# The sample's matrix memory with one sample, head and quarter of value rows in a partition

## Chip, cores and metric

The kernel runs on one NeuronCore of a Trainium2 chip. The metric is the device time of one execution in microseconds; the median of three runs of the kernel before is 1096.04.

## What is computed

One step of a one-layer decoder over 256 prompt rows and 8 sample rows (one new token each), all in float32. Attention heads and mLSTM heads stand side by side; then come an output projection, a norm, and a PEER mixer that gathers 16 experts for each row and each of 8 heads. The part that changes is the sample's mLSTM memory: for each of 8 samples b and 4 heads h a matrix C of 128 value rows (v) by 128 key columns (k):

```
C_new = wc[b, h] * C + ws[b, h] * v[b, h, :, None] * k[b, h, None, :]
num   = C_new @ q                       # one number for each value row
h     = num / max(|n_new . q|, exp(-m))
mixed = [attn * beta_attn, sigmoid(o) * h * beta_mlstm] @ w_out
```

C_new is an output (2 MB), and num goes into the sample rows of the output projection.

## The kernel before

Each engine has a list of instructions of its own, written out by hand in `build`; the lists meet only in semaphores. `E.op(ins, name)` raises a semaphore, `E.wait(name)` waits for its next unseen raise, and `step` is an operation followed by a wait for itself.

**Stages.** The adaptive-norm matrix (`w_ada`) and the input projection (`w_in`) come in blocks of 2 MB; beside them the sample attention reads its key pages. Then the prompt attention and the two chunks (c = 0, 1) of the prompt's mLSTM run. From the prompt attention on, PE also consumes the value pages of the sample attention, in 32 groups of four pages of 256 KB (below a "page", 0 to 31, is such a group of about 1 MB). `values(n)` takes the next n of them with four matmuls each and raises `kv_used`; it is put by hand between other matmuls. SP loads the pages (L464) into a ring of four places: page x is issued when page x - 4 is consumed. Other loads stand between them in SP's list (L470 to L492): two blocks of `w_out`, the write of the modulation rows to DRAM (`mods`, L482), their broadcast loads (`GV`, L486) and the norm's gains.

**The memory.** The state lies with v in partitions and (b, h, k) in columns, two tiles `CS` of 128 x 2048, loaded by POOL's queue in runs of 512 bytes. k and q are needed as rows that are the same in all partitions, so PE multiplies a one-hot column with `W2` (`kq_rows`: one pair of 512-column matmuls a sample, k and q, in two row groups) into two banks. DVE goes over the samples (L1818 to L1825): C times wc, k times v's column (`evT`), their sum, times q, a reduction into `numS`. wc comes to all partitions by a matmul with ones, `evT` by four transposes. The pairs 2 to 7 stand between the matmuls of the output projection's first tile (`smem_and_values`), each after a wait for `kq_used`.

**After the second chunk** (`chunk_done`) PE does the small matmuls of the memory, the transposes of the prompt's state (`state_T`), and the transposes of the mixed rows of both prompt tiles (`mix_T`); ACT copies and stores the prompt's state and copies each tile's transposes to `HT`. A matmul (L846) clears the bank of the second 16 pages ahead of page 16. After the transposes come two pages, two more, and the output projection `y_rows(t, j)` of prompt tile t and column block j. DVE norms tile 0, then tile 1 with the sample attention's last steps between: `last_values` (L1719) needs all 32 pages, `sample_rows` needs PE's gate matmul over `VO` (L2050) and the memory's numbers, which PE turns back to rows out of `numS` (L1042). After tile 1, DVE does the top-k of the first query group, and POOL starts the gathers.

**The gathers.** 264 gathers of `expert_u` and 256 of `expert_v`, of 128 rows of 4 KB each, fill the rest of the span.

## Time and profile before

| | us |
|---|---|
| runs | 1095.98, 1096.04, 1099.24 |
| profiled execution, time | 1098.61 |
| profiled execution, span | 1096.7 |
| PE busy, matmuls | 859.5 |
| DVE busy | 750.3 |
| POOL busy | 634.4 |
| ACT busy | 101.8 |

The span runs from the first to the last instruction of the trace. Busy time is a sum over stages with different limits; what a change in one stage is worth is read from the waits of that stage. One float32 matmul is two MATMUL instructions in the trace, a transpose is one. Times in the rows below count from the span's start.

### The profile page before, as it was taken

To read this page: it belongs to the slowest core of one execution; us is meant where nothing else is said; L and a number is where in the kernel's file an instruction comes from. 1 tells how busy PE (TensorE), PEld (TensorE's weight loads), DVE (VectorE), ACT (ScalarE), POOL (GpSimd) and SP (SyncE) were. 2 spreads that over 40 slices of the span, in tenths; PEclk is the share of its full clock that TensorE was granted. 3 is DMA by queue.
4 is the path that set the end of the run, shared out by engine and by line. 5 is a ranking of instruction groups with operands and counts; after the bars stand their busy time and mean duration, and the time that the engine had idled before them with its cause. 6 is when DMAs were issued, how large, how long until landed. Compare 5 with 4: busy or idle time off the path is not lost.

```text
span 1096.7 us, 10252 instructions
## 1 busy us (share of the span) xinstructions
PE 859.5 (78%) x3071; PEld 319.0 (29%) x3071; DVE 750.3 (68%) x1708; ACT 101.8 (9%) x324; POOL 634.4 (58%) x608
## 2 busy tenths in 40 slices
PE   2799995587799986988887877778767777777776
PEld 0475644144332473322322111111111111111111
DVE  2358789544567898776676777676876677677654
ACT  0111111371010121000001000000100000000000
POOL 0035556941000056777777777777777777777772
PEclk8899996689779987999998999999999999999998
DMA  9979999689999999999999999999999999999995
GB/s 318 387 253 371 386 393 383 253 321 355 321 329 359 311 327 407 409 410 409 409 410 409 409 409 409 409 409 410 409 411 410 409 410 408 405 409 409 405 403 199
DMA packets 142684, 413.21 MB, mean 377 GB/s; under 512 B 14931, under 2 KB 24056, under 8 KB 139532
## 3 DMA queue, kind: packets, MB, share of 16 engines
q0 software_dynamic: 76608, 278.97, 64.2%
q1 hardware_dynamic: 50900, 110.13, 27.8%
q10 hardware_dynamic: 15122, 23.47, 6.1%
q8 instruction: 24, 0.39, 0.1%
q14 instruction: 30, 0.25, 0.1%
HBM read 406.18 MB, written 6.37 MB: 376 GB/s over the span
## 4 chain that ended last, share of the span: by engine, by line
DMA 38%; POOL 20%; PE 15%; DVE 10%; issue 9%; SPq 6%; ACT 2%; ACTq 0%; POOLq 0%; DVEq 0%; PEldq 0%
DMA ring<-in_expert_v,vidx 19%; POOL ring L593 17%; DMA ring<-in_expert_u,idx 9%; PE bank L661 7%; PE bank L664 6%; DMA ring<-in_cache_k 6%; SPq L464 4%; DMA ring<-in_w_ada 3%; DVE ring L1946 2%; SPq L459 2%; DVE ra L1599 1%; POOL ht L559 1%; DMA ring<-in_cache_v 1%; PE bank L672 1%; POOL mod L557 1%
## 5 line engine op out<-in xcount | busy, mean ns | idle before, releaser
L664 PE MATMUL bank<-ring,mix 128*32 128x512 f32 (+1 forms) x1088 | 461.7, 605 | 124.1 <-DMA ring<-in_expert_v,vidx 115.8
L1946 DVE CUSTOM_DVE_ANT_0 ring<-ring,bank 128x1024 f32<-128x1024 f32 x256 | 311.4, 1217 | 161.8 <-DMA ring<-in_expert_u,idx 160.4
L593 POOL DMA_INDIRECT ring<-in_expert_u,idx x264 | 253.4, 960 | 104.4 <-issue 68.6
L593 POOL DMA_INDIRECT ring<-in_expert_v,vidx x256 | 244.7, 956 | 81.2 <-issue 57.9
L664 PEld LDWEIGHTS bank<-ring,mix 128*32 128x32 f32 (+1 forms) x1088 | 89.1, 110 | 461.0 <-DMA ring<-in_expert_v,vidx 283.1
L549 POOL TENSOR_TENSOR ra<-ra 128x1024 f32<-128x1024 f32 x32 | 75.0, 2346 | 88.5 <-DVE ra L1599 88.5
L1599 DVE TENSOR_TENSOR ra<-ring,bank 128x2048 f32<-128x2048 f32 x32 | 73.1, 2287 | 35.4 <-PE bank L661 19.9
L661 PE MATMUL bank<-ht,ring 128*128 128x264 f32 (+2 forms) x512 | 93.2, 344 | 5.2 <-DVE w L1589 2.6
L537 POOL TENSOR_TENSOR small<-small 128x1 f32<-128x1 f32 (+1 forms) x9 | 7.5, 837 | 148.3 <-DVE small L1850 121.8
L661 PEld LDWEIGHTS bank<-ht,ring 128*128 128x128 f32 x512 | 81.5, 199 | 17.4 <-issue 7.6
L661 PE MATMUL bank<-ring,ht 128*128 128x512 f32 (+1 forms) x240 | 81.8, 599 | 1.9 <-ACT ht L1428 0.8
L661 PEld LDWEIGHTS bank<-ring,ht 128*128 128x128 f32 (+1 forms) x240 | 31.8, 163 | 48.0 <-issue 46.9
L661 PE MATMUL bank<-ring,small 128*9 128x512 f32 x192 | 32.3, 797 | 16.4 <-DMA ring<-in_w_ada 16.0
L664 PE MATMUL bank<-ring,lt 128*8 128x512 f32 x256 | 34.7, 645 | 11.5 <-DMA ring<-in_cache_v 11.0
L1611 DVE TENSOR_REDUCE w<-ra 128x32 f32<-128x1024 f32 x32 | 38.8, 1214 | 2.7 <-POOL ra L549 1.5
L672 PE MATMUL bank<-cst,mix 128*128 128x128 f32 (+1 forms) x40 | 10.1, 349 | 24.9 <-DVE mix L1982 24.2
L1482 ACT ACTIVATE small<-small 128x16 f32<-128x16 f32 (+1 forms) x17 | 3.7, 215 | 269.1 <-DVE small L1963 269.1
L661 PE MATMUL bank<-ht,mod 128*128 128x264 f32 x96 | 23.5, 395 | 0.0
L1946 DVE DVE_READ_ACCUMULATOR2_ANT small<- 128x1 f32 x264 | 21.7, 82 | 0.0
L1444 ACT ACTIVATE small<-small 128x16 f32<-128x16 f32 x17 | 5.3, 309 | 167.5 <-DVE small L1903 167.5
L661 PEld LDWEIGHTS bank<-ht,mod 128*128 128x128 f32 x96 | 17.6, 190 | 9.3 <-issue 6.7
L1276 ACT ACTIVATE r<-bank 128x264 f32<-128x264 f32 (+1 forms) x22 | 9.8, 447 | 96.9 <-PE bank L661 96.9
(334 smaller groups left out, 753.7 us busy)
## 6 DMA issues: line engine op xcount, KB each, us to landing
ring<-in_cache_k SPq DMA_DIRECT2D x128, 256.0 KB, 8.4
ring<-in_cache_v SPq DMA_DIRECT2D x128, 256.0 KB, 5.7
ring<-in_w_ada SPq DMA_DIRECT2D x10, 2048.0 KB, 10.5
ring<-in_w_in ACTq DMA_DIRECT2D x5, 2048.0 KB, 14.8
ring<-in_expert_u,idx POOLq DMA_INDIRECT x264, 13.0
ring<-in_w_in SPq DMA_DIRECT2D x2, 2048.0 KB, 20.5
ring<-in_w_ada ACTq DMA_DIRECT2D x2, 2048.0 KB, 10.7
ring<-in_w_out SPq DMA_DIRECT2D x2, 2048.0 KB, 12.5
```

Of the source, the lines that this page charges most:

```text
L459: pages = [q.value_load(ptab[0:1, e:e + 1]) for e in entries]
L464: q.dma_start(ring_t[:, 8192 + at:8192 + at + N], rows[bass.ds(page, 1), :, :].rearrange("g r n -> (g r) n")).then_inc(sems(f"kv{x % 4}"), 16)
L549: E.op(g.tensor_tensor(part[:, :, 0:AD // 2], part[:, :, 0:AD // 2], part[:, :, AD // 2:], ALU.add), "kp_folded")
L557: step(g.tensor_tensor(TAP[:, :, 0:SEQ - sh], QKT[:, 8:16, 0:SEQ - sh], cwv[:, :, j:j + 1].broadcast_to([P, 8, SEQ - sh]), ALU.mult))
L559: step(g.tensor_tensor(QK[:, :, sh:SEQ], QK[:, :, sh:SEQ], TAP[:, :, 0:SEQ - sh], ALU.add))
L593: nc.gpsimd.indirect_dma_start(ring_t[:, to:to + DM], None, table, bass.IndirectOffsetOnAxis(index[:, at:at + 1], 0)).then_inc(sems(f"{rin ...
L661: return nc.tensor.matmul(out, lhsT, rhs, start=start, stop=stop)
L664: return nc.tensor.matmul(out, lhsT, rhs, start=False, stop=False, skip_group_check=True)
L672: return nc.tensor.transpose(out, in_, cst[0:rows, C_EYE:C_EYE + rows])
L1599: E.op(v.tensor_tensor(KP[x % 2].rearrange("p (g n) -> p g n", g=4), pages, bank[4 + b % 2][:].unsqueeze(1).broadcast_to([P, 4, AW]), ALU. ...
L1611: E.op(v.tensor_reduce(LK[b % 2][:, x % 4 * 32:(x % 4 + 1) * 32], KP[x % 2].rearrange("p (x d) -> p x d", d=AD)[:, :, 0:AD // 2], AX, ALU. ...
L1946: E.op(v.tensor_tensor_reduce(out=u, in0=u, in1=h2, scale=1.0, scalar=0.0, op0=ALU.mult, op1=ALU.add, accum_out=w[:, k:k + 1]), "u_slot_free")
```

## The change

The state's layout changes: partition (b, h, x) now holds the value rows 32x to 32x + 31 of sample b and head h, 4096 columns (32 value rows by 128 keys). That is contiguous in DRAM, 16 KB a partition, loaded and stored in two halves of 8 KB. wc is then one number in each partition, k and q are one row of 128, and a value row's factor is one of 32 columns.

- PE spreads k and q once: eight matmuls with a new 0/1 matrix in the constants (968 columns become 1256), on the heads' rows of `KQN`. wc comes by one matmul with `KQW` (8 x 128) as weights and one column moving; v's factors by 16 matmuls with 8 x 128 weights and 32 columns moving, summed in one bank. All of them stand between `chunk_done` of the second chunk and `state_T`.
- All `kq_rows` with their waits and banks are gone, and four matmuls of kqn_T with ACT's copy of their result, and two memsets of `W2`.
- DVE does eight steps of four operations over 512 columns.
- `numS` is turned back by 16 matmuls with every 16th column of the unit matrix as weights, in place of four transposes.
- Between the projection's matmuls stand only pages, single ones: 16 and 17 after `mix_T(1)`, 18 and 19 next, 20 to 22 in tile 0, 23 to 27 in tile 1, 28 to 31 after it.
- SP: the mods write goes ahead of pages 18 and 19, to after the first `w_out` block; the GV loads from after pages 22 and 23 to after 18, 19 and the second `w_out` block; the gains from after pages 24 and 25 to after 22 and 23.

```diff
+    spread = np.zeros((P, 2 * SPREAD))
+    for b in range(NB):
+        spread[b, 16 * b + 15] = 1.0
+        spread[b, SPREAD + 16 * b + 12:SPREAD + 16 * b + 16] = 1.0
...
-                if c == 9:
+                if c == 8:
                     q.wait_ge(sems("ada_out"), 12)
                     q.dma_start(mods[:, 2 * DM:], MOD[0:NB + 1, 2 * DM:]).then_inc(sems("mods_out"), 16)
-                elif c == 11:
+                elif c == 9:
                     q.wait_ge(sems("mods_out"), 16)
                     for v, n in enumerate((2, 4, 3)):
                         load(GV[:, v * DM:(v + 1) * DM], mods[NB:NB + 1, n * DM:(n + 1) * DM].partition_broadcast(P), "ln1_in")
-                elif c == 12:
+                elif c == 11:
                     q.wait_ge(sems("state_T_out"), 1)
...
+                q.dma_start(CS[e], A["state_C"].rearrange("o b h (x v) k -> (o b h x) (v k)", x=4)[:, 2048 * e:2048 * (e + 1)]
+                            ).then_inc(sems("cs_in"), 16)
...
-                        tr(bank[5 + k // 4][0:NB, (k % 4) * P:(k % 4 + 1) * P], YS[:, (k + 4) % 8, :])
-                    for k in range(4):
-                        m = mm(bank[6][32:32 + NB, k * P:(k + 1) * P], YS[:, k, :], eye)
+                        m = tr(bank[5 + k // 4][0:NB, (k % 4) * P:(k % 4 + 1) * P], YS[:, (k + 4) % 8, :])
                     E.op(m, "kqn_T")
...
                 E.wait("chunk_done")
+            spread = lambda at: cst[0:NB, C_SPR + at:C_SPR + at + P]
+            for e in range(2):
+                for h in range(MH):
+                    mm(bank[5][:, P * (1 + e):P * (2 + e)], spread(SPREAD + 12 - 4 * h), KQN[:, e * N + h * P:e * N + (h + 1) * P],
+                       start=(h == 0), stop=(h == MH - 1))
             E.wait("smem_in")
-            E.op(mm(bank[5][:, 0:32], ones8, KQW), "smem_mm")
+            E.op(mm(bank[5][:, 0:1], KQW, cst[0:NB, C_UPTO + NB - 1:C_UPTO + NB]), "smem_mm")
             E.wait("smem_in")
-            for h in range(MH):
-                m = tr(bank[6][:, h * 8:(h + 1) * 8], EV[:, h * P:(h + 1) * P])
+            for y in range(16):
+                m = mm(bank[6][:, 0:32], spread(15 - y), EV[:, 32 * y:32 * (y + 1)], start=(y == 0), stop=(y == 15))
             E.op(m, "smem_mm")
...
             mix_T(0, 0)
-            E.wait("ev_out")
-            E.wait("pool_zero")
-            kq_rows(0)
             E.wait("mixT_out")
             mix_T(1, 0)
             values()
             E.wait("state_T_out")
             E.wait("mixT_out")
-            kq_rows(1)
             values()
...
+                    if k in ks:
+                        values(1)
...
-            for j in range(2):
-                block_in(BO + j)
-                m = y_rows(0, j, smem_and_values(j))
-            E.op(m, "y_mm")
+            block_in(BO)
+            y_rows(0, 0, page_at(4))
+            block_in(BO + 1)
+            E.op(y_rows(0, 1, page_at(0, 4)), "y_mm")
...
-            E.wait("kq_used", 2)
-            y_rows(1, 0, page_at(5))
-            E.op(y_rows(1, 1, page_at(0)), "y_mm")
+            y_rows(1, 0, page_at(0, 3, 6))
+            E.op(y_rows(1, 1, page_at(2, 5)), "y_mm")
             values(4)
             h2_T(0)
             E.wait("smem_ready")
-            for h in range(MH):
-                m = tr(bank[5][0:NB, h * P:(h + 1) * P], numS[:, h * 8:(h + 1) * 8])
+            for y in range(16):
+                m = mm(bank[5][0:NB, 32 * y:32 * (y + 1)], cst[:, C_EYE + y:C_EYE + P:16], numS)
             E.op(m, "smem_mm")
...
-            for b in range(NB):
-                C = CS[b // 4][:, b % 4, :, :]
-                E.wait("kq_rows")
-                E.op(v.tensor_tensor(C, C, wcB[:, 4 * b:4 * b + 4].unsqueeze(2).broadcast_to([P, MH, P]), ALU.mult))
-                step(v.tensor_tensor(T4, four(bank[KQ_BANKS[b % 2][0]][:]), evT[:, b:b + 25:8].unsqueeze(2).broadcast_to([P, MH, P]), ALU.mult))
-                step(v.tensor_tensor(C, C, T4, ALU.add))
-                step(v.tensor_tensor(T4, C, four(bank[KQ_BANKS[b % 2][1]][:]), ALU.mult), "kq_used")
-                step(v.tensor_reduce(numS[:, b:b + 25:8], T4, AX, ALU.add))
+            k_row, q_row = (bank[5][:, P * (1 + e):P * (2 + e)].unsqueeze(1).broadcast_to([P, 4, P]) for e in range(2))
+            T4f = R1[:, 16 * R:16 * R + N]
+            for i in range(8):
+                C = CS[i // 4][:, i % 4 * N:(i % 4 + 1) * N]
+                step(v.tensor_tensor(T4, k_row, evT[:, 4 * i:4 * i + 4].unsqueeze(2).broadcast_to([P, 4, P]), ALU.mult))
+                step(v.scalar_tensor_tensor(C, C, wcB, T4f, ALU.mult, ALU.add))
+                step(v.tensor_tensor(T4, four(C), q_row, ALU.mult))
+                step(v.tensor_reduce(numS[:, 4 * i:4 * i + 4], T4, AX, ALU.add))
             q.sem_inc(sems("smem_ready"), 1)
```

## Rows read from the trace of the kernel before

**Rows 1.** The page: GB/s in 40 slices, and the issue of value pages (KB each, us to landing)
```profile
GB/s 318 387 253 371 386 393 383 253 321 355 321 329 359 311 327 407 409 410 409 409 410 409 409 409 409 409 409 410 409 411 410 409 410 408 405 409 409 405 403 199
...
ring<-in_cache_v SPq DMA_DIRECT2D x128, 256.0 KB, 5.7
```

**Rows 2.** The chain that ended last, 255 to 400 us: start us, us, what
```profile
301.09 1.66 PE bank L672 x9
...
304.74 2.19 ACT ht L1428 x8
...
308.94 2.00 PE bank L846 x2
...
363.16 1.30 DVE mix L1840 x2
```

**Rows 3.** Timeline of SP, 215 to 400 us: start, us, engine, line, operation, tiles
```profile
300.60 4.75 SPq L482 DMA_DIRECT2D mods<-mod  x1
312.97 6.00 SPq L464 DMA_DIRECT2D ring<-in_cache_v  x8
...
326.01 1.52 SPq L428 DMA_DIRECT2D mod<-mods  x3
...
338.55 19.53 SPq L464 DMA_DIRECT2D ring<-in_cache_v  x24
```

**Rows 4.** Timeline of PE, 250 to 385 us; in brackets idle time before and releaser
```profile
256.53 0.71 PE L661 MATMUL bank<-cst,w 128*8 128x128 f32 x5
...
294.26 2.03 PE L661 MATMUL bank<-ra 128*128 128x1 f32 x16
...
300.46 0.63 PE L661 MATMUL bank<-r,cst 8*128 8x32 f32 x2 [3.25 <-DVE small L1810]
300.91 0.57 PE L672 MATMUL bank<-cst,sn 8*128 8x8 f32 x4
...
302.53 1.92 PE L672 MATMUL bank<-cst,mix 128*128 128x128 f32 x8
304.38 2.08 PE L661 MATMUL bank<-w,cst 32*128 32x512 f32 x4
...
314.17 1.13 PE L661 MATMUL bank<-w,cst 32*128 32x512 f32 x4
...
343.27 7.99 PE L661 MATMUL bank<-ring,ht 128*128 128x512 f32 x18
```

**Rows 5.** PE in stretches of 1 us: length, busy (instructions), granted clock, DMA share, GB/s
```profile
296.00:297.00 1.00, 1.00 (x11) 0.90 0.87 291
...
305.00:306.00 1.00, 1.00 (x4) 0.50 1.05 387
...
314.00:315.00 1.00, 1.00 (x8) 1.00 0.82 209
```

**Rows 6.** Timeline of DVE, 318 to 372 us
```profile
318.91 0.69 DVE L1821 TENSOR_TENSOR mod<-mod,small 128x512 f32<-128x512 f32 x1
...
340.52 0.69 DVE L1825 TENSOR_REDUCE small<-r 128x4 f32<-128x512 f32 x1
...
367.54 0.69 DVE L1719 TENSOR_TENSOR r<-bank,cst 128x512 f32<-128x512 f32 x1
...
371.75 0.68 DVE L2050 TENSOR_TENSOR mix<-mix,bank 8x512 f32<-8x512 f32 x1
```

**Rows 7.** Timeline of PE, 366 to 376 us
```profile
366.36 1.04 PE L664 MATMUL bank<-ring,lt 128*8 128x512 f32 x8 [0.61 <-DMA ring<-in_cache_v]
...
368.26 0.60 PE L672 MATMUL bank<-cst,small 128*8 128x128 f32 x4
...
369.01 1.88 PE L661 MATMUL bank<-r,cst 128*8 128x512 f32 x4
...
374.77 0.63 PE L672 MATMUL bank<-cst,mix 8*128 8x8 f32 x8
```

**Rows 8.** DMA issues by line, 0 to 36 us: the constants
```profile
cst<-in_consts SPq DMA_DIRECT2D x1, 484.0 KB
```

More of the change, by code:

```diff
@@ L69 @@
 WPITCH = 24 + 32 * PK
+SPREAD = P + 16
 def steps_of(n):
@@ L127, in constants @@
     quarter = np.tile(np.eye(32), (4, 4)) / 4.0
-    cst = np.concatenate([eye, upto, past_t, past_s, head_sum, pick, lower, iota, again, rows_of, own, sel, group, quarter], 1)
+    spread = np.zeros((P, 2 * SPREAD))
+    for b in range(NB):
+        spread[b, 16 * b + 15] = 1.0
+        spread[b, SPREAD + 16 * b + 12:SPREAD + 16 * b + 16] = 1.0
+    cst = np.concatenate([eye, upto, past_t, past_s, head_sum, pick, lower, iota, again, rows_of, own, sel, group, quarter, spread], 1)
     def bucket(d):
@@ L151 @@
 C_QTR = C_GRP + PK
-C_ALL = C_QTR + P
+C_SPR = C_QTR + P
+C_ALL = C_SPR + 2 * SPREAD
 def u_col(s):
@@ L319, in build @@
         st12 = small(12)
-        wcB = small(32)
+        wcB = small(1)
         evT = small(32)
@@ L367, in build @@
         T4 = R1[:, 16 * R:16 * R + N].rearrange("p (h n) -> p h n", h=MH)
-        KQW = R1[0:NB, 16 * R + N:16 * R + N + 32]
+        KQW = R1[0:NB, 16 * R + N:16 * R + N + P]
         VO = R1[:, 16 * R + 2 * N:16 * R + 4 * N].rearrange("p (e n) -> p e n", e=2)
@@ L382, in build @@
         KP = [RA[:, 2048 * (1 + i):2048 * (2 + i)] for i in range(2)]
-        CS = [x.rearrange("p (b h k) -> p b h k", b=4, h=MH) for x in (MOD[:, 0:2048], RA[:, 0:2048])]
+        CS = [MOD[:, 0:2048], RA[:, 0:2048]]
         KQ = 4 * NB
@@ L971, in mix_T @@
                 E.op(m, "tail_mm")
-            def kq_rows(b):
-                if b >= 2:
-                    E.wait("kq_used")
-                for e in range(2):
-                    rows = slice(32 * e, 32 * e + 32)
-                    one_b = cst[rows, C_EYE + 32 * e + b:C_EYE + 32 * e + b + 1].broadcast_to([32, P])
-                    m = mm(bank[KQ_BANKS[b % 2][e]][:], one_b, W2[rows, 0:N])
-                E.op(m, "kq_rows")
             for h in range(MH):
@@ L1005, in y_rows, with page_at @@
                 return m
-            def smem_and_values(j):
+            def page_at(*ks):
                 def between(k):
-                    if k % 2 == 0 and 4 * j + k // 2 + 2 < NB:
-                        kq_rows(4 * j + k // 2 + 2)
-                    if (j, k) in ((0, 3), (0, 7), (1, 4)):
-                        values()
-                return between
-            for j in range(2):
-                block_in(BO + j)
-                m = y_rows(0, j, smem_and_values(j))
-            E.op(m, "y_mm")
+                    if k in ks:
+                        values(1)
+                return between
+            block_in(BO)
+            y_rows(0, 0, page_at(4))
+            block_in(BO + 1)
+            E.op(y_rows(0, 1, page_at(0, 4)), "y_mm")
             def h2_T(t):
@@ L1026, in h2_T @@
                 E.op(m, "tail_mm")
-            def page_at(at):
-                def between(k):
-                    if k == at:
-                        values(1)
-                return between
-            E.wait("kq_used", 2)
-            y_rows(1, 0, page_at(5))
-            E.op(y_rows(1, 1, page_at(0)), "y_mm")
+            y_rows(1, 0, page_at(0, 3, 6))
+            E.op(y_rows(1, 1, page_at(2, 5)), "y_mm")
             values(4)
@@ L1380, in _ @@
                     for e in range(2):
-                        E.op(a.activation(KQN[:, e * N:(e + 1) * N], bank[5 + e][0:NB, :], ACT.Copy))
-                    E.op(a.activation(W2[32:32 + NB, 0:N], bank[6][32:32 + NB, :], ACT.Copy), "kqn_out")
+                        E.op(a.activation(KQN[:, e * N:(e + 1) * N], bank[5 + e][0:NB, :], ACT.Copy), "kqn_out" if e else None)
                     E.wait("sE_args")
@@ L1416, in _ @@
                     for e in range(2):
-                        store(O["C_sample"][:, 4 * e:4 * e + 4].rearrange("o b h v k -> v (o b h) k"),
-                              CS[e].rearrange("p b h k -> p (b h) k"), "cs_stored")
+                        store(O["C_sample"].rearrange("o b h (x v) k -> (o b h x) (v k)", x=4)[:, 2048 * e:2048 * (e + 1)], CS[e], "cs_stored")
                     store(O["n_sample"].rearrange("o b h k -> (o b) h k"), NS.rearrange("b (h k) -> b h k", h=MH))
@@ L1485, in weigh @@
                     if n == 0:
-                        q.wait_ge(sems("pool_zero"), 2)
+                        q.wait_ge(sems("pool_zero"), 1)
                     if n >= 2:
```

13 lines of the change are left out of this document (4 added, 9 removed).

## The prediction

> **What bounds the kernel now.** I read the page's slices first [rows 1]: from the sixteenth slice on, the expert gathers move about 409 GB/s in every slice, and only the slices before, among them the eleventh to fourteenth (274 to 384 us), move 311 to 359. So the end is the time at which the gathers can start, plus a stage that this change doesn't touch. The gathers wait for the index of the first query group, that for DVE's norms of both prompt tiles and for all value pages. Second, the chain of waits between 255 and 400 us [rows 2] shows how it gets there: after the last mLSTM chunk PE does the small memory matmuls, ACT the state store and the mix copies, PE the second mix transpose, the clearing matmul and a page; then SP takes over, later PE, and DVE starts the second tile's norm at 363.16. Third, SP's own timeline [rows 3]: its mods write ends at 305.35, it waits for the page that PE consumes at 312.97, and then issues without any wait until 358.08, 12 pages in 45.1 us. Fourth, PE's and DVE's timelines and the clock per stretch, for what each matmul costs there [rows 4 to 7]. Two streams run from 312.97: SP's issue, which delivers the last page at 366.36 [rows 7], and PE's projection, which lets DVE start at 363.16. They meet almost to the tenth: DVE reaches its values of the last pages at 367.54 [rows 6].
>
> **What goes.** (a) Eight kq_rows pairs. At full clock one pair is 1.13 us [rows 4] at 314.17, seven are 7.4 us of PE (1.06 from start to start); the first, 2.08 us at 304.38, lay in PE's wait for ACT and was free. PE's idle waits for kq_used and pages (about 2 us) may shrink too. (b) One of five DVE operations per memory step: 8 steps times 4 at about 0.72 from start to start are 23 us, against 28 plus waits [rows 6]. It ended at 341.2, and DVE then waited for PE until 347.1, so this is worth nothing by itself. (c) Four matmuls (8 instructions) of kqn_T, on the path to the first page of that stage: 5 took 0.71 us [rows 4] at 256.53, 8 are worth about 0.8. (d) The GV loads move ahead of SP's wait: 1.5 us out of the 45.1 [rows 3] at 326.01, into SP's idle 7.6 us before 312.97, and with them a part of the slow issues: 12 pages at 3.26 (19.53 / 6, [rows 3]) and the other loads make 43.0, so 2.1 are slow issues, about half of them right behind the GV loads (1.1). The mods write (4.75 us) goes before pages 18 and 19; they are then issued by about 305 and wanted only after 312.97, so it is hidden. (e) State loads and stores in long runs: no wait for the loads shows, and the stores end before anyone asks.
>
> **What comes.** All new matmuls of the spread stand behind chunk_done and ahead of state_T, the head of the chain in [rows 2]. They are 8 matmuls of 128 columns (16 instructions), one of 1 column instead of 32, and 16 of 32 columns (32 instructions) in place of 4 transposes. The clock decides the price. Around 297, at the end of a row of one-column matmuls [rows 4] at 294.26 and with PE busy in the record, it fell to half, 1.2 GHz; at 305 it was still there with PE busy again; it is full at 314, after the pages began [rows 5]. The new matmuls are of the same kind, with 8 rows of weights, so I take half clock. 128 columns: 8 instructions from 302.53 to 304.38, 0.23 each [rows 4], 16 are 3.7. 32 columns: bounds from the tiny forms. The 8x128 transposes at half clock took 0.57 for 4, at most 0.14 each; the one matmul pair there took 0.45 until the next began, 0.225 an instruction; and at full clock 16 instructions with one column took 2.03, 0.127 each, while 8 transposes took 0.63 [rows 4, 7]. Matmul instructions thus cost nearly twice a transpose at full clock, and twice 0.127 is near 0.225. I take 0.22: 7.0 us, with 4.2 (0.13 each) as the low end and 7.2 (0.225) as the high one. With 0.45 for the 1-column pair and 0.95 for what stood there before, X = 3.7 + 0.45 + 7.0 - 0.95 = 10.2 us. (If the clock were full, 16 x 0.12 + 0.25 + 32 x 0.127 - 0.95 = 5.3.)
>
> The Trainium skill has a rule on exactly this (TensorE: Matmul & The Clock Gate, section LDWEIGHTS): the load's time goes by the weights' columns, about columns / 1.2 ns, and 8 rows cost as much as 128. It speaks against matmuls with 8 rows and 128 columns of weights. By its figure a load is 107 ns, and an estimate for the 32 loads is 3.4 us; the 0.225 us pair says twice that, and I go by the pair.
>
> Nothing hides X. ACT's state copies, stores and mix copies (302.77 to 306.93), mix_T(1), the clearing matmul and the page all shift with it [rows 2]. Two small terms: (c) takes 0.8 off, and the constants grow from 968 to 1256 columns, 147 KB more beside the present 484 [rows 8] in a start that DMA bounds at about 400 GB/s [rows 1], +0.4. SP is thus released at 312.97 + 10.2 - 0.8 + 0.4 = 322.8, 9.8 later.
>
> **SP's stream.** 45.1 - 1.5 - 1.1 = 42.5 us of issues; the last page's fourth DMA starts 0.3 before their end, at 365.0, and lands 5.7 us later (the page's median, [rows 1]; before it took 8.6, while the C_sample stores were in flight, which now start about 6 us earlier). The last page is at 370.7 instead of 366.36: +4.3.
>
> **PE's stream.** From the release: 12 pages up to y_mm at 0.97, and 32 projection matmuls at 0.88 (18 instructions took 7.99, [rows 4]), are 28.2 + 10.7 = 39, and with a wait of some 2 us for page 20, whose issue only starts at the release, 41. So y_mm of tile 1 is at about 363.8, as before (363.16): the 10 us delay has eaten the 7.4 and 2 us gained. DVE comes to the last pages at 368, ahead of them; the pages are the bound.
>
> **Behind it.** The values' numS goes through 16 matmuls (32 instructions, 8 columns of weights, 32 columns moving) instead of 4 transposes of 0.44 us [rows 7] at 368.26. Full clock; between 0.07 (the tiny transposes, 0.63 for 8) and 0.127 each, 2.2 to 4.1. I take 0.07 since the weights have 8 columns. It delays the gate matmul by 1.8: that ended at 370.9, DVE asked for it at 371.75 [rows 6, 7], so 0.85 of slack hide half, and 0.95 reach DVE. No idle DVE time stands between there and the index.
>
> **Sum.** 4.3 + 0.95 = +5.3 us. The profiled execution took 1098.61 for a span of 1096.7, so it would come to 1103.9; on the median of the runs, 1096.04 (two of three within 0.1 of it, one at 1099.24), it is 1101.3.
>
> **Rivals.** The bound for "no change" is 0.3%, 3.3 us, about what a measurement of this kernel can tell.
> A, the forecast, half clock and 0.22 per small matmul: 1098.5 to 1104.
> B, the other side: PE's clock is full during the spread. Against it stands [rows 5]; for it, that there is a new unbroken stream of 128-column matmuls at its head. Then X is 5.3, and the old pieces up to the release shrink (mix_T 1.97, clear 2.0, page 1.9 to about half, 2.9 saved). Release at 312.97 + 5.3 - 2.9 - 0.4 = 315.0, the last page at 362.9, -3.5, and with the tail -2.5: 1093.5, down to 1092 if pages land in 4.5. It decides for a gain from X below about 7, since the removed kq_rows then leave PE's stream ahead too.
> C: half clock but small matmuls at a transpose's price (0.13). X = 3.7 + 0.3 + 4.2 - 0.95 = 7.3, release +6.9, last page +1.4, tail 0.95: 1098.4, within the bound. (The Trainium skill's 107 ns a load, section LDWEIGHTS as above, points to this case; the transposes agree with it, the matmul pair does not.)
> D: worse. PE feeds pages back too slowly: the issue of page 31 needs page 27 consumed, by my schedule 38.2 us after the release, and SP is ready for it at about 38. Each page that lands at 8.6 instead of 5.7 pushes this on, 3 us more, and the numS matmuls at 0.127 add 1.9: 1106.
> Chances: A 0.48, B 0.2, C 0.22, D 0.1. Slower by over 0.3%: most of A and D, 0.52. Same: C, the part of B above 1092.8 and the edge of A, 0.3. Faster: the rest of B and a shorter page stream in C, 0.18. The range of 8 in 10 leaves out the tail of B and most of D: it reaches from B's end to near D, 1092.5 to 1105.5; A's own is above.
>
> **What would show it.** The trace after should have: a row of 32 small matmuls after the chunk at about 300 that takes 7 us (C: 4, B: 4 at granted 1.00) with the clock at 0.50 until the first page after it; SP's first page of that stage issued at about 323 (C 320, B 315); DVE's memory loop done near 335 and idle afterwards; the last page's matmuls at 371; second tile's norm starting near 364 and a DVE wait before the values of the last pages and one of about 1 us before the gate's sum. The forecast is wrong if SP's release comes before 319, or if the pages stop being the bound: if DVE finds them there, the 7.4 us of PE are a gain after all.

## The result and the profile after

| | before | after |
|---|---|---|
| runs, median | 1097.94 (15 runs) | 1103.37 (15 runs) |
| profiled execution, time | 1098.61 | 1103.57 |
| profiled execution, span | 1096.7 | 1101.8 |
| PE busy, matmuls | 859.5 | 854.3 |
| DVE busy | 750.3 | 746.2 |
| first group's index written, from the span's start | 387.54 | 393.30 |

After over before is 1.0046, interval 1.0036 to 1.0057, that is 5.4 us between the medians. The change is slower by more than 0.3%. PE and DVE are both less busy than before.

The page after: its GB/s in 40 slices and, from its last part, the issue of value pages (KB each, median us from issue to landing). Behind it the line of the index, from DVE's timeline before, 386 to 390 us:

```profile
GB/s 324 387 253 367 386 393 386 243 329 346 319 300 360 295 304 407 408 409 408 410 409 409 409 410 410 408 409 409 410 411 409 409 409 409 408 408 410 406 405 205
...
ring<-in_cache_v SPq DMA_DIRECT2D x128, 256.0 KB, 4.4
```

```profile
387.54 0.17 DVE L1917 SCALAR_TENSOR_TENSOR idx<-small 128x16 uint32<-128x16 f32 x1
```

Against [rows 1] the gathers' slices are as they were. Slice 12 has 300 instead of 329, slice 14 295 instead of 311, slice 15 304 instead of 327: the loss lies ahead of the gathers. From the index to the end of the span it takes 709.2 us before and 708.5 after.

PE's timeline after, 293 to 324 us (start, us, engine, line, operation, tiles, count; in brackets idle time before it and what ended it). It answers to [rows 2, 4]:

```profile
300.39 3.77 PE L663 MATMUL bank<-w,cst 8*128 8x128 f32 x16 [4.33 <-DVE small L1789]
...
304.25 7.01 PE L663 MATMUL bank<-sn,cst 8*128 8x32 f32 x32
311.19 1.11 PE L674 MATMUL bank<-cst,ra 128*128 128x128 f32 x4
...
320.11 4.34 PE L666 MATMUL bank<-ring,lt 128*8 128x512 f32 x20
```

Between the chunk and `state_T` PE now works for 10.8 us, without a gap, where it worked for 0.95. The 32 small instructions alone take 6.94 from their start to the next, 0.217 each. The trace also records their weight loads: the 32 loads (8 rows by 128 columns) fill 6.9 us of the same stretch, so the row lasts as long as its loads. The page that SP waits for comes at 320.11.

The same stretch in pieces of 1 us (length, PE busy and instructions, granted clock, DMA share, GB/s), answering to [rows 5]:

```profile
304.00:305.00 1.00, 1.00 (x7) 0.50 1.07 416
313.00:314.00 1.00, 1.00 (x6) 0.52 1.07 401
...
319.00:320.00 1.00, 1.00 (x2) 0.50 0.15 48
320.00:321.00 1.00, 1.00 (x9) 0.50 0.00 0
...
323.00:324.00 1.00, 1.00 (x8) 0.50 0.74 152
```

PE is busy at a granted 0.50, which is 1.2 GHz, and the DMA queues run nearly empty from 319 to 323. All four places of the ring are full or waiting to be consumed, and SP, which issues in order, has nothing else to give. Over 320 to 330 us the DMA moves 201 GB/s; before it moved 276.

SP's timeline after, 293 to 372 us, answering to [rows 3]:

```profile
322.21 5.17 SPq L468 DMA_DIRECT2D ring<-in_cache_v  x8
...
329.22 5.14 SPq L468 DMA_DIRECT2D ring<-in_cache_v  x8
...
337.92 29.84 SPq L468 DMA_DIRECT2D ring<-in_cache_v  x32
```

SP is released at 322.21 instead of 312.97, 9.24 later. Its GV loads are in its idle time now (305.21 to 308.26), as intended. The last eight pages take 3.73 each, where before six took 3.26.

PE's timeline after, 343 to 378 us, answering to [rows 7]:

```profile
350.88 1.33 PE L666 MATMUL bank<-ring,lt 128*8 128x512 f32 x8 [3.95 <-DMA ring<-in_cache_v]
352.14 4.20 PE L663 MATMUL bank<-ring,ht 128*128 128x512 f32 x6
...
372.10 1.05 PE L666 MATMUL bank<-ring,lt 128*8 128x512 f32 x8 [0.96 <-DMA ring<-in_cache_v]
...
374.10 1.11 PE L663 MATMUL bank<-small,cst 128*8 128x32 f32 x32
```

The transfer behind the first of these waits, from the chain that ended last, 335 to 375 us (start us, us from issue to landing, what), and the memory's stores in the DMA issues of 335 to 370 us (KB each, median us to landing):

```profile
340.19 10.64 DMA ring<-in_cache_v
```

```profile
q10 hardware_dynamic: 320, 2.11, 14.3%
...
out_C_sample<-mod ACTq DMA_DIRECT2D x1, 1024.0 KB, 10.0
out_C_sample<-ra ACTq DMA_DIRECT2D x1, 1024.0 KB, 12.8
```

PE waits 3.95 us for one page (page 24), whose last part takes 10.64 us beside the stores, and the six matmuls behind it take 4.20 where six otherwise take 2.84: the granted clock is 0.50 again there. The last page comes at 372.10 instead of 366.36. And DVE, 342 to 394 us, answering to [rows 6] and to the last line of [rows 2]:

```profile
368.56 1.29 DVE L1819 TENSOR_TENSOR mix<-bank,mod 128x512 f32<-128x512 f32 x2 [11.06 <-PE bank L663]
...
373.28 0.69 DVE L1698 TENSOR_TENSOR r<-bank,cst 128x512 f32<-128x512 f32 x1 [0.43 <-PE bank L666]
...
377.50 0.68 DVE L2029 TENSOR_TENSOR mix<-mix,bank 8x512 f32<-8x512 f32 x1
...
393.30 0.17 DVE L1896 SCALAR_TENSOR_TENSOR idx<-small 128x16 uint32<-128x16 f32 x1
```

DVE's memory loop takes 23.6 us where before a step took 3.50, 28.0 for eight: 4.4 us of work less (DVE's whole busy time fell by 4.1). It is over at 335.7 instead of 341.2, and the time gained ends in idle time: DVE then waits 9.9 us ahead of tile 0's norm and 11.06 ahead of tile 1's. From SP's release to the index it takes 71.1 us, against 74.6 before (387.54 - 312.97). So the account is: release +9.2, the stretch behind it -3.5, index +5.8.

### The profile page after: what moved, and what is told of

It is laid out like the page before. It is cut to its first block, busy times and chain, and to the rows that moved or that the text cites. A ratio compares the mean times of both kernels' runs of the same rounds, so it can differ in the third digit from the quotient of the medians.

```text
span 1101.8 us, 10295 instructions
## 1 busy us (share of the span) xinstructions
PE 854.3 (78%) x3103; PEld 323.2 (29%) x3103; DVE 746.2 (68%) x1700; ACT 101.3 (9%) x323; POOL 631.3 (57%) x606
## 4 chain that ended last, share of the span: by engine, by line
DMA 40%; POOL 19%; PE 16%; issue 9%; DVE 8%; SPq 5%; ACT 2%; ACTq 0%; POOLq 0%; DVEq 0%; PEldq 0%
DMA ring<-in_expert_v,vidx 23%; POOL ring L595 16%; PE bank L663 8%; DMA ring<-in_expert_u,idx 7%; PE bank L666 7%; DMA ring<-in_cache_k 6%; SPq L468 3%; DMA ring<-in_w_ada 3%; DMA ring<-in_cache_v 2%; DVE ring L1925 2%; DVE ra L1578 2%; SPq L463 1%; PE bank L674 1%; POOL ht L561 1%; POOL mod L559 1%
## 5 line engine op out<-in xcount | busy, mean ns | idle before, releaser
L663 PE MATMUL bank<-sn,cst 8*128 8x32 f32 (+2 forms) x54 | 18.7, 488 | 0.7 <-ACT sn L1296 0.7
## 6 DMA issues: line engine op xcount, KB each, us to landing
ring<-in_w_ada SPq DMA_DIRECT2D x10, 2048.0 KB, 10.7
```

The costliest lines, as they stand in the source:

```text
L663: return nc.tensor.matmul(out, lhsT, rhs, start=start, stop=stop)
```

## Experiments

Each ratio is against the kernel before, measured in the same round of runs, with its interval; "release" is SP's first page of the stretch (322.21 after, 312.97 before), "index" DVE's `idx` (393.30 and 387.54). A difference of a few tenths of a us between single traces is not read, and neither is one behind a chunk that ended at another time without saying so.

### e1_spread_moved: the small matmuls behind the release

```diff
                 E.wait("chunk_done")
-            for e in range(2):
-                for h in range(MH):
-                    mm(bank[5][:, P * (1 + e):P * (2 + e)], spread(SPREAD + 12 - 4 * h), ...)
-            E.wait("smem_in")
-            E.op(mm(bank[5][:, 0:1], KQW, ...), "smem_mm")
-            E.wait("smem_in")
-            for y in range(16):
-                m = mm(bank[6][:, 0:32], spread(15 - y), ...)
-            E.op(m, "smem_mm")
...
             mix_T(0, 0)
+            for e in range(2):
+                for h in range(MH):
+                    mm(bank[5][:, P * (1 + e):P * (2 + e)], spread(SPREAD + 12 - 4 * h), ...)
             E.wait("mixT_out")
             mix_T(1, 0)
             values()
+            E.wait("smem_in")
+            E.op(mm(bank[5][:, 0:1], KQW, ...), "smem_mm")
+            E.wait("smem_in")
+            for y in range(16):
+                m = mm(bank[6][:, 0:32], spread(15 - y), ...)
+            E.op(m, "smem_mm")
             E.wait("state_T_out")
```

> The changed kernel with its new small matmuls moved on PE: the eight that spread k and q into the wait for ACT's copy of the first mixed tile, the 17 others behind pages 16 and 17. Nothing else differs. My theory, that the changed kernel is slower because these matmuls (10 us at half clock) stand ahead of the page that releases SP's loads: SP's first load after that wait moves from 322.2 back to about 313, the last page's matmuls from 372.1 to about 363 to 365, the kernel is 6 to 9 us faster than the changed one, so 2 to 4 us faster than before. Behind the pages the 32 small instructions run at full clock, 4 us or less instead of 6.9. Rival: the pages are late because of DMA (the C_sample stores in long runs, the new order of loads), then the last page stays within 2 us of 372 and the time within 2 us of the changed kernel's.

Measured: 1.0023 (1.0007 to 1.0039), about half of the loss; the expected gain on the kernel before did not come, nor did the full clock. The release came at 311.27, ahead of the old one, but the index only at 390.95. PE's timeline, 300 to 324 us:

```profile
309.17 3.60 PE L666 MATMUL bank<-ring,lt 128*8 128x512 f32 x16
...
313.15 7.01 PE L663 MATMUL bank<-sn,cst 8*128 8x32 f32 x32
320.09 3.60 PE L666 MATMUL bank<-ring,lt 128*8 128x512 f32 x16
```

The 7 us stand ahead of pages 18 and 19 now, and are followed by them still at half clock (3.60 for two pages, where full clock takes 1.90). SP gave out two pages at 311.27 and had to wait for these two: pages 22 and 23 start at 322.19, 10.9 behind, instead of some 7 to 8. So the wait has moved by two places in the ring. The row of small matmuls has to be behind four pages, not two, or be shorter.

### e2_stores_late: the memory's stores behind the last page

```diff
-                    for e in range(2):
-                        store(O["C_sample"]..., CS[e], "cs_stored")
                     store(O["n_sample"]...)
...
                 E.op(a.activation(YP[j], bank[6 + j][:], ACT.Copy), "mixT_out")
+            for e in range(2):
+                store(O["C_sample"]..., CS[e], "cs_stored")
```

> The changed kernel with ACT's C_sample, n_sample and m_sample stores... only the two C_sample stores moved to the end of the tail stage, behind the copies of the sample's projection (about 387 us), where no page is in flight. Theory: the stores, 2 MB in long runs at 335.8, push page 24 back, whose last transfer took 10.6 us; PE waited 3.95 us for it, lost its clock and another 1.7 us. Without them page 24 lands in about 5 us, PE's wait at 346.9 is under 1 us, the second tile's norm starts near 364 instead of 368.6, and since SP's issue also waited for page 24's consumption, the last page comes 1 to 3 us earlier: 1 to 3 us faster than the changed kernel. Rival: page 24 is late since SP issued it late (337.9, after four other loads), then the wait stays at 3 to 4 us and nothing moves.

Measured: 1.0068 (1.0043 to 1.0093): not the 1 to 3 us that were expected to be gained. Against the kernel after, the intervals overlap, so no loss is shown either. The profiled execution is the slowest of the eight (1111.96, median 1104.95). Page 24 is there when PE asks for it, and every row behind it has its normal length. PE's timeline, 340 to 360 us:

```profile
346.98 1.05 PE L666 MATMUL bank<-ring,lt 128*8 128x512 f32 x8
...
350.75 1.04 PE L666 MATMUL bank<-ring,lt 128*8 128x512 f32 x8
```

From the release to tile 1's norm it takes 40.2 us (326.56 to 366.78) instead of 46.4, and SP's stream takes 41.2 instead of 45.6. In this execution the chunk ended 3.8 us later than in the trace after (304.19 against 300.39), which explains most of the late release (326.56 against 322.21). So the early stores are what makes page 24 late.

But from the release to the index it is 70.2 against 71.1: only 0.9 of the 6.2 reaches the index. The last page, which bounds it, comes 46.4 behind the release instead of 49.9, so 3.5 us earlier. The other 2.6 are lost behind it: PE waited 3.29 for this page and then worked at half clock, and DVE waited for PE a second time. PE in pieces of 1 us, e2 and then the kernel after, and DVE's timeline of e2, 340 to 385 us:

```profile
373.00:374.00 1.00, 1.00 (x8) 0.50 1.00 347
```

```profile
373.00:374.00 1.00, 1.00 (x12) 1.00 1.02 346
```

```profile
374.96 0.69 DVE L1698 TENSOR_TENSOR r<-bank,cst 128x512 f32<-128x512 f32 x1 [3.88 <-PE bank L666]
...
380.95 0.67 DVE L2029 TENSOR_TENSOR mix<-mix,bank 8x512 f32<-8x512 f32 x1 [1.82 <-PE bank L663]
```

And the later place has a price: from the index to the end it takes 713.4 instead of 708.5. The stores themselves are not what crosses into the stretch that DMA bounds. They go out at 390.76, ahead of the index (396.75), and have landed by 397.2. But SP's list has a wait for them ahead of a 2 MB block of the query weights, whose tile takes the memory's place. SP's timeline, 372 to 425 us, after and e2:

```profile
385.24 0.38 SPq L432 DMA_DIRECT2D mod<-in_w_query  x1
```

```profile
397.20 0.38 SPq L432 DMA_DIRECT2D mod<-in_w_query  x1
```

So this load, and the norm's rows behind it, run beside the gathers now; that they are the 4.9 us is argued from this order, no run moved them alone.

### e3_clock_kept: keep PE busy up to the spread

```diff
+                else:
+                    for _ in range(4):
+                        mm(bank[3][:], eye, cst[:, 0:N])
                 E.wait("chunk_done")
```

The results of these four matmuls are not used.

> The changed kernel with four matmuls of 512 columns (results not used) put into PE's wait for DVE before chunk_done, at 296 to 300.4. Theory of the rival forecast (clock): if the granted clock stays full through the new small matmuls, they take 5 to 6 us instead of 10.8, SP is released 5 to 8 us earlier and the kernel is 4 to 6 us faster than the changed one. My expectation: the clock is full at the start of the row, but tiny matmuls don't hold it (it fell at 296.8 during such a row in both traces), so it falls on the way and the gain is 1 to 4 us. If neither, the release stays at 322.

Measured: 1.0049 (1.0029 to 1.0069), as after. PE's timeline, 290 to 322 us:

```profile
293.81 3.68 PE L663 MATMUL bank<-cst 128*128 128x512 f32 x8
298.89 2.73 PE L663 MATMUL bank<-w,cst 8*128 8x128 f32 x16 [1.41 <-DVE small L1792]
...
301.71 7.01 PE L663 MATMUL bank<-sn,cst 8*128 8x32 f32 x32
```

PE in pieces of 1 us of the same kernel (as above):

```profile
299.00:300.00 1.00, 1.00 (x9) 1.00 1.18 457
300.00:301.00 1.00, 1.00 (x8) 0.54 0.92 356
301.00:302.00 1.00, 1.00 (x7) 0.50 1.05 408
```

The spread starts faster (2.53 instead of 3.58 to the next), but the clock falls within it, and the 32 small ones cost their 7.01 again. So the clock can fall within such a row with PE at work at full clock ahead of it; a wait of 1.41 us for DVE stands between the two here too. (In the trace after, the row of one-column matmuls was over at 296.07, before the clock fell, unlike what the expectation says.) Rival B of the prediction isn't to be had in this way; about 1 us is.

### e4_stores_short_runs: the stores in runs of 512 bytes, as before

```diff
-                        store(O["C_sample"]...[:, 2048 * e:2048 * (e + 1)], CS[e], "cs_stored")
+                        for odd in range(2):
+                            store(O["C_sample"]...[:, 8 * e:8 * (e + 1), odd, :],
+                                  CS[e].rearrange("p (v z k) -> p v z k", z=2, k=P)[:, :, odd, :], "cs_stored")
```

> The changed kernel with the C_sample stores in runs of 512 bytes (even and odd value rows in separate transfers) as the kernel before had them, at the same place. If the length of the runs is what lets the stores crowd out page 24, its wait on PE (3.95 us) falls to under 1.5 us, the stores land after 18 to 26 us instead of 10 to 13, and the time falls by 1 to 2 us. If it is only their place (335.8 instead of 341.3), the wait stays at 3 to 4 us.

Measured: 1.0056 (1.0036 to 1.0075). The stores land after 16.3 and 23.4 us instead of 10.0 and 12.8, page 24 comes with a wait of 1.30 instead of 3.95, and tile 1's norm starts at 364.23 instead of 368.56. Yet DVE then stands before the last pages. DVE's timeline, 350 to 400 us:

```profile
364.23 1.29 DVE L1821 TENSOR_TENSOR mix<-bank,mod 128x512 f32<-128x512 f32 x2 [7.24 <-PE bank L663]
...
373.50 0.69 DVE L1700 TENSOR_TENSOR r<-bank,cst 128x512 f32<-128x512 f32 x1 [4.97 <-PE bank L666]
...
394.17 0.18 DVE L1898 SCALAR_TENSOR_TENSOR idx<-small 128x16 uint32<-128x16 f32 x1
```

From the release to the index it is 71.3 against 71.1. The form of the stores decides which wait shows (PE's before page 24, or DVE's before page 31), and not the time: the expected 1 to 2 us did not come.

### e5_spread_behind_19: the small matmuls behind four pages

```diff
             E.wait("state_T_out")
             E.wait("mixT_out")
             values()
+            E.wait("smem_in")
+            E.op(mm(bank[5][:, 0:1], KQW, ...), "smem_mm")
+            E.wait("smem_in")
+            for y in range(16):
+                m = mm(bank[6][:, 0:32], spread(15 - y), ...)
+            E.op(m, "smem_mm")
```

The rest is as in e1: nothing behind `chunk_done`, and the eight matmuls that spread k and q in PE's wait for ACT.

> The changed kernel with the eight spread matmuls in PE's wait for ACT and the 17 others behind page 19, when four pages have brought the clock up. In the run that put them behind page 17 they still took 6.9 us at half clock and page 18 came 9 us late, so SP waited again at 322. Theory: now SP's loads run through from about 312, the 32 small instructions take 4 us or less at full clock, the last page's matmuls come at 363 to 366, the kernel is about 0.5% faster than the changed one and within 0.3% of the kernel before. Rival: from 340 on the pages are bound by DMA bytes and not by the release (in that run the last page was 4 us after DVE was ready for it), then the last page stays at about 368 and the kernel 0.2% slower than before.

Measured: 1.0023 (1.0008 to 1.0038), no better than e1: half of the 0.5% that were expected against the kernel after. The profiled execution is the slowest of the twelve (1104.32, median 1100.74), so it shows a bad case. The chunk ended 1.4 us later here than in the trace after, and the release still came at 314.46, 7.8 ahead of it. The four pages went in a row, first at half and then at full clock (32 instructions in 6.34), and the 32 small ones took 4.81 instead of 7.01. Most of what was gained was lost in the ring: the last page comes only 1.5 us earlier (370.65 against 372.10). SP's timeline, 310 to 372 us:

```profile
314.46 5.17 SPq L468 DMA_DIRECT2D ring<-in_cache_v  x8
...
...
330.85 35.06 SPq L468 DMA_DIRECT2D ring<-in_cache_v  x32
```

Its waits in the same stretch (engine, line, what was waited for, us in total, times, longest):

```profile
SPq L468 <- PE bank L666: 8.5, 5, 4.8
```

The last eight pages take 35.06 instead of 29.84; SP waits for PE to consume a page for 3.7 us of that, against 2.3. The page stream starts 7.8 us earlier and ends its issue 1.8 us earlier (365.91 against 367.76), and DVE stands 5.31 us before the last pages. As in e2, PE is at half clock behind its wait for the last page (3.07 us), and the index comes at 394.25. The waits for places are rival D's mechanism: the gaps between the pages in PE's list were laid out for another start. They are 3.7 us of the 35.06; the rest of the slow issue isn't explained. The rival in the expectation, that bytes bound the pages from 340 on, isn't it: from 340 to 350 the DMA moves 251 GB/s here and 414 in the kernel after.

### e6_before_plus_matmuls: only the new small matmuls, in the kernel before

```diff
                 E.wait("chunk_done")
+            for e in range(2):
+                for h in range(MH):
+                    mm(bank[5][:, P * (1 + e):P * (2 + e)], cst[0:NB, C_UPTO:C_UPTO + P], KQN[:, e * N + h * P:e * N + (h + 1) * P], ...)
...
+            for y in range(16):
+                mm(bank[6][:, 64:96], cst[0:NB, C_UPTO:C_UPTO + P], EV[:, 32 * y:32 * (y + 1)], ...)
```

Their results are not used.

> The kernel before with the new kernel's small matmuls added at their place (8 of 128 columns, 16 of 32 columns, 8 x 128 weights, results not used), nothing removed. It prices the addition alone. Theory: SP's release comes 10 us later, at about 323, PE's stream too, and as both streams set the end, the kernel is 8 to 10 us slower than before; the difference to the changed kernel (5 us) is what the removals are worth. Rival: the delay is mostly absorbed, as SP's loads and the pages catch up, then it is 5 us slower, like the changed kernel, and the removed pairs are worth nothing.

Measured: 1.0081 (1.0065 to 1.0097), +8.9 us. PE's timeline, 296 to 316 us:

```profile
298.01 3.78 PE L661 MATMUL bank<-w,cst 8*128 8x128 f32 x16 [3.55 <-DVE small L1816]
...
301.87 7.01 PE L661 MATMUL bank<-sn,cst 8*128 8x32 f32 x32
```

From the chunk's end to the release it takes 22.8 us (298.01 to 320.81), against 12.5 in [rows 3, 4]: +10.3. And +8.9 arrive at the end. So this is the price of the matmuls by themselves, with nothing else of the change, and everything else of the change together gives back 0.35%, 3.8 us, give or take 2 by the intervals.

### e7_loads_as_before: SP's order as in the kernel before

```diff
-                if c == 8:
+                if c == 9:
                     q.wait_ge(sems("ada_out"), 12)
                     q.dma_start(mods[:, 2 * DM:], MOD[0:NB + 1, 2 * DM:]).then_inc(sems("mods_out"), 16)
-                elif c == 9:
+                elif c == 11:
                     q.wait_ge(sems("mods_out"), 16)
...
-                elif c == 11:
+                elif c == 12:
                     q.wait_ge(sems("state_T_out"), 1)
```

> The changed kernel with the mods write, the GV loads and the gains at their old places in SP's list. My sum gave the move of the GV loads 1.5 us and another 1.1 for slow issues, so this should be 1.5 to 2.6 us slower than the changed kernel, if SP's issue after the release bounds the pages. If the stores' burst or PE bound them, it is the same within 1 us.

Measured: 1.0075 (1.0059 to 1.0092), so SP's new order is worth 0.29%, 3.2 us, give or take 2; the 2.6 that were taken lie within. In the traces, with releases 0.1 apart, the last page comes at 374.94 instead of 372.10 and the index at 396.13 instead of 393.30, +2.8 each. Tile 0's norm waits until 359.16. DVE's timeline, 350 to 400 us:

```profile
359.16 1.29 DVE L1819 TENSOR_TENSOR mix<-bank,mod 128x512 f32<-128x512 f32 x2 [23.45 <-DMA mod<-mods]
...
376.12 0.69 DVE L1698 TENSOR_TENSOR r<-bank,cst 128x512 f32<-128x512 f32 x1 [0.76 <-PE bank L666]
```

The norm waits for seven loads on one semaphore, the three GV loads and the four of the gains; the last of them goes out at 348.30 (335.87 in the kernel after, where the same wait ends at 345.64). DVE, idle since its loop, stands 23 us for it. Still it is ready for the values of the last pages 0.76 us before PE has worked off the last page, so the late page sets the index and DVE's standstill is just hidden. PE waited 5.20 for page 24. Beside e6 this points to where the 3.8 us come from that the rest of the change gives back: if the two add, 3.2 of them are the order of SP's loads, and little is left for eight `kq_rows` pairs and the 4.4 us of DVE.

### e8_early_release: the new layout with the small matmuls out of the way

```diff
+                else:
+                    for e in range(2):
+                        for h in range(MH):
+                            mm(bank[3][:, P * (1 + e):P * (2 + e)], spread(SPREAD + 12 - 4 * h), ...)
                 E.wait("chunk_done")
...
             mix_T(0, 0)
+            values()
             E.wait("mixT_out")
             mix_T(1, 0)
-            values()
             E.wait("state_T_out")
-            E.wait("mixT_out")
             values()
+            E.wait("smem_in")
+            E.op(mm(bank[3][:, 0:1], KQW, ...), "smem_mm")
+            E.wait("smem_in")
+            for y in range(16):
+                m = mm(bank[6][:, 0:32], spread(15 - y), ...)
+            E.op(m, "smem_mm")
+            E.wait("mixT_out")
```

The matmuls behind `chunk_done` are gone from there; the prompt state's transposes go to bank 5 instead of 3. Not in the cut: ahead of the last block of the projection PE also waits for DVE's memory loop (`smem_ready`).

> An attempt at a better kernel: the changed one with the spread matmuls in PE's wait ahead of chunk_done (in another bank), pages 16 and 17 in PE's wait for ACT ahead of the second tile's transposes, 18 and 19 behind these, then the 17 small matmuls. SP is released at about 308, before the kernel before had it (313). If the release sets the end, the last page comes at 360 to 363 and the kernel is 2 to 5 us faster than before (0.2 to 0.5%). If DMA bytes bound the stretch from 313 on, it is within 0.2% of the kernel before.

Measured: 0.9975 (0.9953 to 0.9997), and in a second round of runs, e10_early_release_again,

> The better kernel (early release, spread in PE's wait, small matmuls behind page 19) once more beside the one above, on the same chip. Expected again 0.2 to 0.5% faster than before, with the last page's matmuls near 362 and the index near 383.

0.9988 (0.9968 to 1.0007). The first interval lies just below 1 and the second does not, so a gain on the kernel before is likely and small. Against the kernel after it is 0.6 to 0.7% less. PE's timeline of e8, 293 to 318 us:

```profile
306.55 1.90 PE L666 MATMUL bank<-ring,lt 128*8 128x512 f32 x16
...
312.33 3.82 PE L663 MATMUL bank<-sn,cst 8*128 8x32 f32 x32
```

Here `values()` stands ahead of the wait for ACT's mix copies. The two pages run at full clock (1.90), the release is at 310.77, pages 18 and 19 follow, and the same 32 small instructions take 3.75 us to the next, 0.117 each; their recorded weight loads fill 3.7 of it. The clock fell right behind them (granted 0.50 from 316 to 319), and the eight projection instructions there took 5.26 instead of 3.70. But PE then waited 1.96 for page 20, so nobody was delayed. In e10 the row took 4.45. DVE waited 1.90 before the last pages, and the index is at 383.11 (386.80 in e10).

### e9_before_early_release: the same move in the kernel before, and nothing else

```diff
             mix_T(0, 0)
+            values()
             E.wait("ev_out")
             E.wait("pool_zero")
             kq_rows(0)
             E.wait("mixT_out")
             mix_T(1, 0)
-            values()
             E.wait("state_T_out")
+            values()
             E.wait("mixT_out")
             kq_rows(1)
-            values()
```

> The kernel before, in its old layout, with pages 16 and 17 moved ahead of kq_rows(0) and of the wait for ACT's copy of the first mixed tile, and 18 and 19 behind the second tile's transposes, ahead of kq_rows(1): the same early release as in the better kernel, without the new layout. It tells what of that kernel's 0.25% is the release and what the layout. If the release is all, this is 0.2 to 0.3% faster than before as well. If the layout's saving on PE (seven pairs, 7.4 us, against 4 us of small matmuls) and on DVE matters once the matmuls are out of the way, this is within 0.1% of before, since the second tile's norm can't start before 361 to 363.

Measured: 0.9970 (0.9958 to 0.9982), 1094.0 us, the lowest median of all. PE's timeline, 300 to 316 us:

```profile
307.80 1.27 PE L846 MATMUL bank<-cst 8*128 8x512 f32 x2
309.00 1.90 PE L664 MATMUL bank<-ring,lt 128*8 128x512 f32 x16
...
312.91 1.90 PE L664 MATMUL bank<-ring,lt 128*8 128x512 f32 x16
```

SP's timeline, 296 to 320 us:

```profile
310.25 6.04 SPq L464 DMA_DIRECT2D ring<-in_cache_v  x8
```

Pages 16 and 17 are consumed in PE's wait for ACT's copies, which was idle or filled with `kq_rows(0)` before. The release comes at 310.25 although the chunk ended 3.4 us later in this execution, and the DMA moves 388 GB/s from 310 to 320 us instead of 314. The index is at 384.26, 3.3 earlier. The old layout with this one move is at least as fast as the new one with it: the gain of e8 is the release's, and none of it needs the new layout.

## Why the prediction was right, and where it was off

The time (1101.3 on 1096.04, +5.3) and the way to it were borne out: +5.4 on the medians, +5.8 at the index, +5.0 in the profiled execution (1103.57, against 1103.9 predicted). Point by point:

- **What bounds.** The gathers take their 709 us whenever they start, in the traces of before, after, e3, e8 and e9 alike (709.2, 708.5, 709.3, 708.4, 708.2); of all traces only e2's is above, for a reason of its own. The index decides.
- **What stands between the last page and the index.** 21.2 us in before, after, e3, e6, e7 and e8, where PE's clock is 1.00 behind the wait for page 31. In e1, e2, e4, e5 and e10 it is 0.50 there, and the stretch takes 22.7 to 23.8. The prediction's fixed distance holds for the kernel after, whose PE waited only 0.96; a page stream with a longer last wait loses part of its gain there.
- **X, the small matmuls.** 3.58 + 0.28 + 6.94 from start to start, 10.8 in all. `state_T` followed 10.8 behind the chunk instead of 0.95, and stood at 311.19 instead of 301.41: +9.8, against 10.2 predicted. The choice of half clock and 0.22 an instruction was the one that decided. Measured are 0.217 at 1.2 GHz and, in e8, 0.117 at 2.4 GHz; a transpose's price (rival C, 0.13) does not hold for them. The Trainium skill (TensorE: Matmul & The Clock Gate, section LDWEIGHTS) gives 107 ns for a load of 128 columns, however few its rows are. By that rule e8's 117 ns at full clock nearly agree; at half clock the trace has twice as much (217 ns), and there the measurement decides.
- **Release.** 322.21, predicted 322.8. e6 shows that next to nothing hides it: +10.3 at the release, +8.9 (within 1.8) at the end. The two small terms of the sum, -0.8 and +0.4, can't be told: the chunk ended at 300.39 instead of 300.46, a moment that varies by 6 us from one execution to the next.
- **What goes.** That DVE's shorter loop (4.4 us less) is worth nothing and that kq_rows are eaten by the delay held: e8, with both savings, and e9, with neither, have equal releases (310.8, 310.3) and end at nearly the same time. The third term, the GV loads, held too: SP's time between the pages shrank by 2.8 us (8.2 to 5.4) against the predicted 1.5 + 1.1, and e7 without the new order has its last page and its index 2.8 later.
- **SP's and PE's streams, and the stores: the step that failed.** The prediction has 42.5 us of issues, then a landing of 5.7, and says of the stores that they "end before anyone asks". Measured: 45.6 and 4.6. The stores go out at 335.81, 5.5 earlier than before, in runs of 8 KB, and land in 10.0 and 12.8 us instead of 18.0 and 25.9. Beside them page 24's last part took 10.6 us from its issue to its landing. PE waited 3.95 for it, and lost 1.7 more on it and behind it at half clock (1.33 and 4.20 instead of 1.04 and 2.84), so that tile 1's norm began at 368.56 (predicted 363.8) and SP had to wait 2.3 us for places in the ring (0.8 before, where the prediction read no wait). e2, without the stores, had SP's stream at 41.2 and no wait at page 24. So the early stores cost the last page about 3 us, offset by the shorter landing and the release: 372.10 against 370.7. The pages stayed the bound, but only just (DVE waited 0.43 us for the last one), where the prediction had DVE ready at 368 and the page at 370.7. The index hardly depends on the stores (e2 and e4, from the release: -0.9 and +0.2), because PE's clock was at half behind the longer wait for the last page. (The prediction counts 12 pages in PE's stream and sums them to 10.7 us, which is 11 at 0.97; measured, 11 are consumed behind the release.)
- **The tail.** 0.95 was predicted and 0 measured: the 32 instructions with 8 columns of weights took 1.04 us, 0.033 each, not 0.07, and the sum over `VO` had no wait (377.50). Where PE's clock was at half behind the last page, DVE did wait there: 1.38 in e1, 1.82 in e2, 1.60 in e5. This miss of -0.95 and the one of +1.4 at the last page nearly cancel; that the total is within half a us is partly luck.
- **Rivals.** B fell with the granted clock of 0.50 and e3. C fell with 0.217. D did not happen in full (SP waited 2.3 us), but it is what e5 ran into when the release was moved without the gaps behind it.

What stays open: why page 31's wait differs so much between variants with similar page streams (0.96 after, 3.29 in e2, 1.67 in e4), why the clock falls in one row of small matmuls and only behind another, and how much of the 3.8 us of the rest of the change is kq_rows alone; it was not run by itself.

## What to carry to other kernels

When a ring of buffers feeds the stretch, look for the consumer's instruction that frees the first place, and count everything that stands ahead of it on its engine: there 10 us of matmuls that hardly compute cost 9, while 4 us of DVE and 7 of PE less behind it were worth next to nothing. Move the consumption that frees the ring ahead of the engine's waits before anything is made shorter; here that one move in the old kernel was faster than the whole new layout. When it moves, the gaps between the later consumptions must suit it too, or the wait comes back some places further on in the ring.

## What the hardware showed that was not expected

- A float32 matmul instruction with 8 x 128 weights and 32 columns moving costs 0.217 us at 1.2 GHz and 0.117 at 2.4 (e8); with 128 x 8 weights and 32 columns moving, 0.033 at 2.4. In both forms the recorded weight loads fill the row (6.9 of 6.94 us, 3.7 of 3.75, 1.0 of 1.04). The price goes with the weights' columns, 128 against 8, and not with their rows, 8 against 128.
- The clock fell during the row of small matmuls in e3 although PE had been working at full clock up to 1.4 us before, and right behind the row in e8, where a wait of only 0.66 us stood ahead of it. The pieces at 0.50 [rows 5] have PE busy for the whole microsecond, before as after. A busy PE in the record doesn't mean a full clock.
- Stores in runs of 8 KB (320 packets on their queue instead of 4160 for the same 2.11 MB, 14.3% instead of 20.0% of the 16 engines over 335 to 370 us) are over in about half the time. The page loads beside them have a lower median and a longer tail: 5.6 us and at most 10.6, against 6.5 and at most 9.1 with short runs (6.7 and 8.5 in e4), and 4.2 and 6.6 without the stores (e2).
- From one execution to the next the end of the second chunk lay anywhere between 298.0 us (e6) and 304.2 (e2). Part of it is seen in the clock: the mLSTM's 16 one-column matmuls [rows 4] took 2.03 us in some executions and 3.76, at half clock, in others (e2, e5, e7, e9). Two single traces of this stretch have to be lined up at the chunk's end before a difference is read.
